# Reordering the four mixers of a hybrid backbone layer, with a new memory plan for them

### What is the reference?

```python
m_l = _ada(cond_lat, ada_w[i], ada_b[i])          # (c @ ada_w + b), six rows: shift, scale, gate x 2
m_c = _ada(cond_ctx, ada_w[i], ada_b[i])
pl = _split_in(_modulate(_rmsnorm(x_lat, norm_mix_g[i]), m_l[0], m_l[1]) @ w_in[i])
pc = _split_in(_modulate(_rmsnorm(x_ctx, norm_mix_g[i]), m_c[0], m_c[1]) @ w_in[i])
s5_c, s5_l = s5_mixer(pc[1], pl[1], ...)          # a complex scan over time, 16 groups x 64 states
gla_c, gla_l = gla_mixer(pc[2:7], pl[2:7], ...)   # gated linear attention in chunks of 64
ssd_c, ssd_l = ssd_mixer(pc[7:], pl[7:], ...)     # convolution, then a scan in chunks of 64
mix_l = concat([fourier_mixer(pl[0], four_w[i]), s5_l, gla_l, ssd_l])
x_lat = x_lat + m_l[2] * (mix_l @ w_out[i])
h_l = _modulate(_rmsnorm(x_lat, norm_ffn_g[i]), m_l[3], m_l[4])
f_l = moe_ffn(h_l, router_w, router_b, exp_w_gu, exp_b_gu, exp_w_dn, exp_b_dn)   # top 4 of 32
return _rmsnorm(x_lat + m_l[5] * f_l, final_g)
```

### Which lines change?

The input projection's blocks come in another order, the ring has four slots in place of five, and the mixers' tiles lie elsewhere. `Cc` and `T5` have their own places: `Cc` no longer needs `hbuf`, and `T5` lies over `VT`, which is free when `D` has been multiplied. The S5 matrices and `D` now come between the projections of B/C and of q/k, the lag loads are issued right after `D`, and the projections of q, k, v, r, z and Fourier run on TensorE before `Yt`. Condition rows 2 to 5 and the Fourier mixer's products move behind `Yt`, among GLA's steps, and the first two blocks of the output projection move into SSD. The lag loads and the S5 output's way through DRAM are all issued by GpSimd (POOL).

```diff
-FR = 5
+FR = 4
 MIX = (NSLOT - FR) * SLOT
-WIN_ORDER = (W_FOUR, W_U, W_X, W_BC, W_QK, W_V, W_R, W_MISC, W_Z)
+WIN_ORDER = (W_U, W_X, W_BC, W_MISC, W_QK, W_V, W_R, W_Z, W_FOUR)
...
-        T5 = mix(4096, 4096).rearrange("p (g d m) -> p g d m", g=NG, d=2)
-        Cc = hbuf[:, :].rearrange("p (g r m) -> p g r m", g=16, r=2)
+        V = mix(0, 4096).rearrange("p (g r m) -> p g r m", g=16, r=2)
+        W = mix(0, 6144).rearrange("p (c o g t) -> p c o g t", c=NCH, o=2, g=16)
+        VT = mix(6144, 4096).rearrange("p (g r n) -> p g r n", g=16, r=2)
+        T5 = mix(6144, 4096).rearrange("p (g d m) -> p g d m", g=NG, d=2)
+        Cc = mix(10240, 4096).rearrange("p (g r m) -> p g r m", g=16, r=2)
...
-                if n == AT[("win", W_U)]:
+                if n == AT[("win", W_MISC)]:
                     sp.dma_start(const[:, P:], t["const"][:, P:]).then_inc(const_in, 16)
...
             pool.wait_ge(scratch_zeroed, 32)
-            pool.wait_ge(T_free, 1)
+            ring.wait_filled(pool, "D3")
             for j in range(Q):
-                pool.dma_start(T5[CH * j:CH * (j + 1), :, 0, :],
-                               scratch[0, :, :, 7 - j:15 - j, :].rearrange("c g x k -> c g (x k)")).then_inc(T_in, 16)
+                for d in range(2):
+                    pool.dma_start(T5[CH * j:CH * (j + 1), :, d, :],
+                                   scratch[d, :, :, 7 - j:15 - j, :].rearrange("c g x k -> c g (x k)")).then_inc(T_in, 16)
...
# ScalarE: the copies out of PSUM follow the new order; it issues no lag load any more
-            act.wait_ge(T_free, 1)
-            for j in range(Q):
-                act.dma_start(T5[CH * j:CH * (j + 1), :, 1, :],
...
# VectorE: Cc right after the S5 matrices, before the convolution; gabs before the scan
+            link(mul(Cr, power_of(pC, 0), channel_of(cT[:, 0])))
...
+            link(v.scalar_tensor_tensor(Ci, Ci, -1.0, cct, ALU.mult, ALU.subtract), "Cc_done")
             ring.wait_emptied(dve, "C")
...
-            ring.wait_filled(dve, "z")
-            Cr, Ci = (Cc[:, :, r, :].rearrange("p g (m c) -> p g m c", m=Q) for r in range(2))
...
+            ring.wait_emptied(dve, "zg1")
+            link(v.scalar_tensor_tensor(gln, gz, -1.0, gz, ALU.mult, ALU.max), "gabs")
             ring.wait_emptied(dve, "D3")
...
# TensorE's program, names of its steps in order
-four u cpar x BC qk v r VT Kr Kq misc z | Fourier | D zg ada2 ada3 Yt Y
-ada4 ada5 wo0 glu | kd att ds wo1 og gss | shift router | SSD with wo2, wo3
+u x cpar BC VT Kr Kq misc | D | qk zg v r z four | Yt Y
+ada2 kd att ds Fourier(with ada3) og gss ada4 glu ada5 | shift router wo0 | SSD with wo1, wo2, wo3
```

More of the change, by code:

```diff
@@ L157 @@
     + [("ar1", "act"), ("at0", "dve"), ("at1", "dve")] + [(f"xn{k}", XN_BY[k % 2]) for k in range(5, KT)]
[L158 to L162, removed]
-    + [(f"D{i}", "act") for i in range(4)]
[L164 to L167, removed]
+    + [("u0", "act"), ("u1", "act"), ("x0", "act"), ("x1", "act"), ("cpar0", "act"), ("cpar1", "act"), ("B", "act"),
+       ("C", "act")] + [(f"VT{i}", "act") for i in range(8)]
+    + [("Kr0", "act"), ("Kr1", "act"), ("Kq0", "act"), ("Kq1", "act"), ("misc", "act")]
+    + [(f"D{i}", "act") for i in range(4)]
+    + [("q", "act"), ("k", "act"), ("zg0", "act"), ("zg1", "act"), ("v0", "act"), ("v1", "act"), ("r", "act"),
+       ("z", "act"), ("four", "act"), ("Yt", "act"), ("Y", "act"), ("ar2", "act"), ("kd0", "act"), ("kd1", "act"),
+       ("at2", "dve")]
+    + [(f"att{i}", "dve") for i in range(4)] + [(f"ds{n}", "dve") for n in range(NCK)]
+    + [("fA0", "act"), ("fA1", "act"), ("ar3", "act"), ("fB", "act"), ("at3", "dve"), ("fW", "act"), ("og0", "dve"),
+       ("og1", "dve"), ("gss", "act"), ("ar4", "act"), ("at4", "dve"), ("glu", "act"), ("ar5", "act"), ("at5", "dve")]
     + [("shB0", "act"), ("shB1", "act"), ("cB", "dve")]
@@ L179 @@
                  1 if b[0] in TURNED_FIRST else 2)
-FOUR_FROM = [name for name, _ in BANKED].index("ar4")
+FOUR_FROM = [name for name, _ in BANKED].index("shB0")
 class BankRing:
@@ L378, in backbone @@
         y_dram = nc.dram_tensor("s5_outputs", (NG, CH, Q, LCH), F32).ap()
[L380 to L386, removed]
+        gz = mixT[:, 0:4, :].rearrange("p (d k) t -> p d (k t)", d=2)
+        gln = mixT[:, 4:8, :].rearrange("p (d k) t -> p d (k t)", d=2)
+        gb = gz
+        gluw = mix(3584, 512).rearrange("p (k n) -> p k n", k=2)
+        fourw = mix(4096, 512).rearrange("p (k n) -> p k n", k=2)
+        fA = mix(4608, 1024).rearrange("p (a f n) -> p a f n", a=2, f=2)
+        go, gsq, grs, gsl = (mix(4096 + 512 * i, 512).rearrange("p (a t) -> p a t", a=2) for i in range(4))
         qin = mix(6144, 512).rearrange("p (d t) -> p d t", d=2)
@@ L389, in backbone @@
         kdT = mix(7168, 1024).rearrange("p (d a n) -> p d a n", d=2, a=4)
[L390 to L393, removed]
+        att = mix(8192, 2048).rearrange("p (d a h t) -> p d a h t", d=2, a=2, h=4)
+        SM = mix(10240, 2048).rearrange("p (d j n) -> p d j n", d=2, j=4)
+        Srun = mix(12288, 512).rearrange("p (d n) -> p d n", d=2)
         fin5 = [hbuf[:, 2048 + 512 * i:2560 + 512 * i].rearrange("p (a t) -> p a t", a=2) for i in range(4)]
@@ L415, in backbone @@
         cond = ext[:, 0:256].rearrange("p (k x) -> p k x", k=KT)
-        ada_sb = [hbuf[:, 1024 + 256 * i:1280 + 256 * i] for i in range(2)] + [mixT[:, 4 + i, :] for i in range(4)]
+        U = ext[:, 256:1280].rearrange("p (g c) -> p g c", g=NG)
+        kqsb = ext[:, 1280:1792].rearrange("p (d g c) -> p d g c", d=2, g=NG)
+        ada_sb = [hbuf[:, 1024 + 256 * i:1280 + 256 * i] for i in range(2)] + [ext[:, 256:512]] * 4
         rwg = proj[:, 0:256].rearrange("p (k e) -> p k e", k=KT)
@@ L614, in _ @@
             pool.wait_ge(scratch_zeroed, 32)
-            pool.wait_ge(T_free, 1)
+            ring.wait_filled(pool, "D3")
             for j in range(Q):
-                pool.dma_start(T5[CH * j:CH * (j + 1), :, 0, :],
-                               scratch[0, :, :, 7 - j:15 - j, :].rearrange("c g x k -> c g (x k)")).then_inc(T_in, 16)
+                for d in range(2):
+                    pool.dma_start(T5[CH * j:CH * (j + 1), :, d, :],
+                                   scratch[d, :, :, 7 - j:15 - j, :].rearrange("c g x k -> c g (x k)")).then_inc(T_in, 16)
+            pool.wait_ge(S("SHm_done"), 1)
+            pool.dma_start(fourw, t["four_w"][0].rearrange("(k p) n -> p k n", p=P)).then_inc(fw_in, 16)
+            pool.dma_start(gluw, t["s5_w_glu"][0].rearrange("(k p) n -> p k n", p=P)).then_inc(glu_in, 16)
+            ring.wait_emptied(pool, "Y")
+            for i in range(Q):
+                pool.dma_start(y_dram[:, :, i, :].rearrange("g h c -> h g c"), YS[CH * i:CH * (i + 1), :, :]
+                               ).then_inc(S("y_stored"), 16)
+            pool.wait_ge(S("y_stored"), 16 * Q)
+            pool.dma_start(ychunks.rearrange("p a i c -> p a (i c)"),
+                           y_dram.rearrange("(a g) h i c -> (g h) a (i c)", a=2)).then_inc(S("y_in"), 16)
             pool.wait_ge(S("ms_ready"), 1)
-            pool.tensor_tensor(r2, ms, neghalf[:, 0:1].to_broadcast([P, 2]), ALU.pow).then_inc(S("r2_ready"), 1)
+            pool.tensor_tensor(r2, ms, neghalf.to_broadcast([P, 2]), ALU.pow).then_inc(S("r2_ready"), 1)
             for a in range(2):
@@ L726, in _, with lat_rows, conv_input @@
             act.dma_start(u_dram.rearrange("(a g) h j c -> (g h) a (j c)", a=2), uT).then_inc(S("u_stored"), 16)
+            act.wait_ge(S("xbc_zeroed"), 1)
+            def lat_rows(tile):
+                return tile[:, NCTX + 4:].rearrange("p (r w) -> p r w", w=CSZ + 4)[:, :, 2:2 + CSZ]
+            def conv_input(i, name):
+                ring.wait_filled(act, name)
+                if name != "C":
+                    nc.scalar.copy(xbc[:, i, 2:2 + NCTX], bank(name)[:, 0:NCTX])
+                lat = bank(name)[:, NCTX:] if name != "C" else bank(name)[:, 0:NLAT]
+                ring.mark_emptied(nc.scalar.copy(lat_rows(xbc[:, i, :]), lat.rearrange("p (r w) -> p r w", w=CSZ)),
+                                  name, "act")
+            conv_input(0, "x0")
+            conv_input(1, "x1")
             for r in range(2):
@@ L734, in _ @@
                 ring.mark_emptied(ins, f"cpar{r}", "act")
[L736 to L754, removed]
+            conv_input(2, "B")
+            conv_input(3, "C")
             VTf = VT.rearrange("p g r n -> p (g r n)")
@@ L761, in _ @@
                 copy_out(f"Kq{d}", kqsb[:, d], bank(f"Kq{d}").rearrange("p (g x) -> p g x", x=2 * CH)[:, :, 0:CH])
[L762 to L767, removed]
             copy_out("misc", miscT, bank("misc"))
-            copy_out("z", zT.rearrange("p a t -> p (a t)"), bank("z"))
-            for i in range(2):
-                copy_out(f"fA{i}", fA[:, i].rearrange("p f n -> p (f n)"), bank(f"fA{i}"))
-            copy_out("fB", fourT.rearrange("p a t -> p (a t)"), bank("fB"))
```

(250 more changed lines are left out.)

119 lines of the change are left out of this document (42 added, 77 removed).

### What did one profiled run look like?

The page is one execution under the profiler, slowest core; times in us unless marked ns, Lnnn a source line. Parts: engine busy times, 40 slices in busy tenths (PEclk is TensorE's granted clock), DMA queues, the critical chain, the costliest instruction groups (busy, mean ns, idle before and its releaser), DMA issues.

```text
span 1341.3 us, 16607 instructions
## 1 busy us (share of the span) xinstructions
PE 1182.9 (88%) x6601; PEld 522.4 (39%) x6602; DVE 348.0 (26%) x789; ACT 206.9 (15%) x313; POOL 37.5 (3%) x60
## 2 busy tenths in 40 slices
PE   5899815786699999999999999999999999999996
PEld 3448603575533333333333333333333333333333
DVE  1870674365311111111111211112111111111113
ACT  2202212140201111111111111111111111111111
POOL 1210110000100000000000000000000000000000
PEclk9999957887779999999999999999999999999998
DMA  9833496301739999999999996999999999999993
GB/s 373 242 82 104 131 248 193 123 1 63 278 141 430 428 429 429 428 429 428 430 428 429 428 399 282 430 428 428 430 428 428 429 429 429 429 428 429 429 428 131
DMA packets 56779, 452.80 MB, mean 338 GB/s; under 512 B 11364, under 2 KB 22930, under 8 KB 32050
## 3 DMA queue, kind: packets, MB, share of 16 engines
q1 hardware_dynamic: 47712, 445.76, 79.9%
q10 hardware_dynamic: 7410, 3.83, 1.7%
q0 software_dynamic: 1632, 2.87, 1.5%
HBM read 450.11 MB, written 2.33 MB: 337 GB/s over the span
## 4 chain that ended last, share of the span: by engine, by line
DMA 43%; PE 43%; DVE 8%; SPq 2%; issue 1%; ACT 1%; ACTq 0%; DVEq 0%; POOLq 0%; POOL 0%; PEldq 0%
DMA arena<-in_exp_w_gu_dram 40%; PE psum L2115 18%; PE psum L2139 6%; PE psum L1629 5%; PE psum L1795 3%; PE psum L1560 2%; DMA arena<-in_w_in_dram 2%; DMA arena<-s_lags 1%; PE psum L2086 1%; PE psum L1675 1%; SPq L518 1%; PE psum L2073 1%; DMA arena<-in_w_out_dram 1%; DVE arena L945 1%; SPq L500 1%
## 5 line engine op out<-in xcount | busy, mean ns | idle before, releaser
L2115 PE MATMUL psum<-arena,small 128*64 128x512 f32 x2112 | 470.0, 596 | 36.0 <-DMA arena<-in_exp_w_gu_dram 36.0
L2115 PEld LDWEIGHTS psum<-arena,small 128*64 128x64 f32 x2112 | 145.3, 137 | 359.3 <-issue 282.6
L2139 PE MATMUL psum<-arena,small 128*64 128x512 f32 x1056 | 233.9, 595 | 0.0
L1525 DVE TENSOR_SCALAR small<-psum 128x512 f32<-128x512 f32 x33 | 22.8, 691 | 458.5 <-PE psum L2115 458.5
L2139 PEld LDWEIGHTS psum<-arena,small 128*64 128x64 f32 x1056 | 72.9, 137 | 142.8 <-issue 142.8
L902 ACT ACTIVATE small<-small 128x512 f32<-128x512 f32 x33 | 20.8, 630 | 508.1 <-DVE small L1525 508.1
L1499 DVE TENSOR_SCALAR small<-psum,ext 128x256 f32<-128x256 f32 x34 | 16.5, 484 | 284.8 <-PE psum L2079 284.8
L1629 PE MATMUL psum<-hbuf,arena 128*128 128x256 f32 (+1 forms) x240 | 79.2, 488 | 5.0 <-DMA arena<-in_w_in_dram 2.6
L2086 PE MATMUL psum<-small 64*128 64x256 f32 x544 | 78.6, 409 | 1.3 <-DVE small L945 1.3
L2057 PE MATMUL psum<-proj,ext 128*64 128x512 f32 x272 | 65.9, 606 | 1.6 <-DVE ext L1487 1.6
L2086 PEld LDWEIGHTS psum<-small 64*128 64x128 f32 x544 | 48.3, 189 | 36.0 <-issue 28.9
(11 more groups left out here) (346 smaller groups left out, 801.7 us busy)
## 6 DMA issues: line engine op xcount, KB each, us to landing
arena<-in_exp_w_gu_dram SPq DMA_DIRECT2D x128, 2048.0 KB, 23.4
arena<-in_exp_w_dn_dram SPq DMA_DIRECT2D x64, 2048.0 KB, 21.7
arena<-in_ada_w_dram SPq DMA_DIRECT2D x24, 1024.0 KB, 10.9
arena<-in_w_in_dram SPq DMA_DIRECT2D x8, 1024.0 KB, 18.0
arena<-in_w_out_dram SPq DMA_DIRECT2D x4, 1024.0 KB, 12.7
const<-const_dram SPq DMA_DIRECT2D x1, 1982.5 KB, 24.3
proj<-in_ctx_dram SPq DMA_DIRECT2D x2, 512.0 KB, 4.9
proj<-in_x_dram SPq DMA_DIRECT2D x2, 512.0 KB, 6.2
```

Source lines behind the costliest of these rows:

```text
L2115: ins = mm(psum[q, b_, :], hg[:, c % 4, c // 4, :], slot(c)[:, 1024 * h + 512 * b_:1024 * h + 512 * (b_ + 1)], start=False, stop=(c == KT ...
L2139: ins = mm(psum[q, 3, :], aT[:, j % 4, j // 4, :], slot(8 + c)[:, 1024 * a + 512 * h:1024 * a + 512 * (h + 1)], start=(j == 0), stop=(j == ...
```

### How fast was the old version?

| what | value |
|---|---|
| time, median of 3 runs | 1341.67 us (1339.83 to 1342.68) |
| profiled execution, its own time / its span | 1343.11 us / 1341.3 us |
| PE busy | 1182.9 us (88%) |
| PE weight load busy | 522.4 us (39%) |
| DVE busy | 348.0 us (26%) |
| ACT busy | 206.9 us (15%) |
| DMA moved | 452.80 MB, mean 338 GB/s |
| chain that ended last, largest shares | DMA of `exp_w_gu` 40%, PE L2115 18%, PE L2139 6%, PE L1629 5%, PE L1795 3% |

### Faster or slower?

New time over old: 0.9577, so faster.

The changed kernel takes 1285.46 us (median of 4 runs, 1282.17 to 1286.34) against 1341.84 us (median of 4, 1339.83 to 1342.68) for the kernel before on the same chip: a ratio of 0.9577, 95% interval 0.9558 to 0.9597. That is 56.4 us less; 1302 us was predicted, with 1286 as the lower bound. The profiled execution has a span of 1283.6 us, 57.7 us shorter than before.

A forecast was written before the change was run, and what follows sets the result against it. The prediction took TensorE's 32.4 us hole at Yt, behind the scan and lag loads, as the bound. Yt 58 us earlier, some 17 deferred, leaves about 41; 1341.7 less 41, with a small allowance, gives 1302 us, range 1286 to 1320.

The forecast's parts named there:

- The chain would come apart: Ahead of Yt: scan (24 us) and lag loads (about 25 us) fit beneath about 46 us of projections; Yt near 150, not 208.
- Of the 58 us, 17 are only deferred: Fourier products (9 us) and two sets of condition rows (about 8 us) only move behind Yt, leaving about 41 us gained.
- gaps of GLA: Behind Yt: Fourier and condition rows fill a few gaps of GLA, an extra gain given no size.
- a clock that falls less: TensorE's granted clock, 0.52 in the hole and about 0.84 after it, may fall less; no gain in us given.
- the allowance that made it 1302: A small allowance, its size not stated, applied to 1341.7 less 41 to give 1302 us.
- The four-slot ring holds up the last set of rows: Behind GLA: condition rows wait for their blocks in the four-slot ring, mostly the last set, some 8 to 10 us.
- similar waits of before: Waits on the chain before, 9.8 us for condition rows and 12.1 us for the output projection's block, about cancel the ring's.
- Waits of 12 us or more for each of four sets: Slower case: TensorE waits in series for condition rows and output blocks, clock falls, experts start late; 1350 us, slower chance 0.04.
- The experts keep their pace: The expert phase begins when the mixers end and keeps its pace, so the shift reaches the end whole.
- the missing preload: The first expert's pieces can no longer load early, as slot 0 is read last; routing covers that.

### Why was the prediction right in direction and missed in size?

**The main cause.** The 56.4 us come from the stage ahead of Yt: TensorE starts Yt, the product that joins the lag matrix `T5` and the scan's result, at 151.0 us in place of 208.0. A wait of 32.4 us for the lag loads has gone; holding those loads back behind the scan brought 18.4 us of wait back and took 1304.6 us, and multiplying the projections before the S5 matrices brought 30.6 us back and took 1315.9 us. A further 24.1 us are the Fourier products (9.0 us) and condition rows 2 and 3 (15.1 us, waits for their blocks included), which left this stage; with 13 us of these products put back, Yt started 20.0 us later and the kernel took 1304.2 us. By the traces, 2.6 us more are a wait for the block of `u`, which stood behind the load of the constants before and stands ahead of it after, and 2.3 us were lost, as the first projection starts at 40.26 us in place of 37.98; no run took these two alone. Together they make 56.8 of the 57.0 us of TensorE's own time. Before, the Fourier products and the condition rows ran beneath VectorE's chain from Cc at 145.5 us to the lag loads, so they cost nothing there; with that chain under the projections, TensorE itself sets when Yt starts, and every product ahead of it counts.

**The chain would come apart; Yt near 150 us, 58 us earlier, without a wait.** Right. Yt starts at 151.02 us, 57.0 us earlier, with 0.3 us of idle time before it. VectorE ends the scan at 141.0 us.

**Of the 58 us, 17 are only deferred and cost the same behind Yt.** This is the step that failed. The work was 17.6 us at the durations of before, so its size was right, but the stages behind Yt did not get longer by it: Yt to the end of the output projection's stage took 138.6 us before and 139.0 us after, 0.4 us more in place of 17. Idle time there fell by 9.7 us, and steps that did not change ran 7.5 us faster. The prediction named both, gaps of GLA and a clock that falls less, but its sum has no term for them: 1341.7 less 41 is 1300.7, and the allowance that made it 1302 goes the other way.

Two runs show which of the deferred work was free. With the first two Fourier products (5.7 us) put back ahead of Yt the kernel took 1285.6 us, no change: Yt came 10.0 us later, and 9.4 us of it came back. For them the step held. With the products of condition rows 2 and 3 (7.3 us) put back too, it took 1304.2 us. The stretch from Yt to the shift products behind GLA had less to do than with the Fourier products alone put back, and yet took 59.7 us in place of 51.5 (1.9 us of it a pause within Yt for which the trace shows no wait). So the condition rows cost nothing behind Yt, and their absence costs time there. They stand in time in which TensorE would wait anyway, for VectorE and ScalarE to make GLA's inputs (2.2 us of wait after, 7.0 us with the rows taken out), and without them GLA's output step ran at half clock (11.59 us for a piece that takes 7.22 us in the changed kernel).

The Fourier products were not free in this way, and still the stages behind Yt are no longer than before. What made up for them is seen in the traces only. GLA now comes ahead of condition rows 4 and 5 and of the `glu` product, whose wait of 4.2 us is gone. The first output block stands where a wait of 3.5 us ahead of SSD was. The three waits for VectorE before and among the ds products, 3.3 us in all, are down to one of 0.9 behind them. No run took these apart, so how much each gave stays open.

**The clock.** The granted clock was 0.52 in the hole before, 0.82 on average from Yt to the end of the output projection before, and 0.88 after; of its two levels, 1.2 and 2.4 GHz, rows near 0.5 show the lower one throughout. With condition rows 2 and 3 multiplied ahead of Yt it was 0.51 in the 11.6 us that followed a wait of 3.2 us. The Trainium skill, "TensorE: Matmul & The Clock Gate", section "What's actually happening", says that the throttled state is the default and that activity releases it; by that rule, filler work between waits also speeds up its neighbours. The traces agree: GLA's output step ran at 1.00 where a set of condition rows stood ahead of it, with the first Fourier products or without them, and at 0.51 where neither did.

**The four-slot ring holds up the last set of rows by 8 to 10 us, which cancels against similar waits of before.** That it cancels came true, the size did not. On the chain, blocks of condition rows 5 take 11.22 us, but TensorE waits only 3.7 us for condition rows behind Yt, as the turning of row 4 and the `glu` product stand between. Before, it waited 5.3 us for them there, and 0.8 us for the output projection's block. The prediction counted more for before: of its 9.8 us, 4.5 stood ahead of Yt, beneath the chain that ended with the lag loads and not on it, and its 12.1 us are a load that ran while TensorE waited those 5.3 and 0.8 us and multiplied between. Waits of 12 us or more for each of four sets, the way to a slower kernel, did not come. No run changed the ring's size alone.

**The experts keep their pace and the missing preload is covered.** Right. The first expert's loads start at 289.1 us, where before they started at 241.8, but from the end of the output projection's stage to the first expert matmul it is 24.7 us in both, with a DMA share of 1.00 in place of 0.83, and the expert phase takes 968.8 us against 969.7.

### What carries over to other kernels?

When work moves from a stage where the engine is full to one where it waits, do not price it at its duration in both: list the waits that stand where it lands, and count only what exceeds them. Here, condition rows that landed on waits cost nothing, and Fourier products that landed where TensorE was busy cost about their duration. Then ask what the clock does there: with the rows gone, GLA's output step took 11.6 us in place of 7.2. A long round trip (here, lags to DRAM and back skewed, about 25 us) needs a place of its own for its result before it can start early, and then enough independent work behind the start; the first without the second kept a hole of 30.6 us.

### What did the runs show of the hardware beyond expectation?

While the 16 lag loads run, 2 MB in all, the DMA engines are at a share of 0.99 to 1.02, and yet all that is moved is only about 100 GB/s (98 in the changed kernel, 105 with the projections first), where the expert phase has 428 to 430 GB/s at a share near 1. Their time from first issue to last landing was 22.5 us when two engines issued eight each (before), and 27.4 us (loads held back behind the scan) and 25.1 us (projections first) when GpSimd issued all sixteen. With two engines the issue took 5.3 us instead of 9 us. What else was loading differed among the three, so this compares more than the issuers. It agrees with the Trainium skill, "DMA: Bandwidth & Descriptors", section "Issuing engines are not separate DMA queues", which says that issuing from several engines saves only the issuing time: here 3 to 5 us of 25.

With condition rows 2 and 3 ahead of Yt, the granted clock stayed at 0.51 through the 11.59 us of GLA's output step, in which TensorE was busy 10.28 us. The 13.89 us before it had a mean clock of 0.86, with 9.80 us busy, and ended in the wait of 3.2 us. Why the clock stayed low was not tried.
